# RWKV core: a unit's preparation begins two ticks sooner, with VectorE's part over more ticks

## The edit

The front's steps get ticks of their own: -2, -1, 0, 2, 3, 4, 5 in place of 0 to 5. VectorE's scan has a step of its own (tick 2), the key change the next (tick 3), then the added key, own key and `pr` (tick 4), then the scaled keys (tick 5). On the other engines the low-rank matmuls go from tick 0 to -2, ScalarE's tanh from 1 to -1, GpSimd's part from 2 to 0, and ScalarE's exponentials from 4 to 3. GpSimd's fetch of the next low-rank weights goes from tick 0 to tick 4. A negative tick lies in the unit before, so -2 is its tick 8.

```diff
-    FRONT, INNER, BACK, PERIOD = 6, 8, 18, 20
+    FRONT, INNER, BACK, PERIOD = (-2, -1, 0, 2, 3, 4, 5), range(6, 14), range(14, 32), 20
...
-                t = self.PERIOD * p + self.PERIOD // 2 * z
-                for part, n in (("front", self.FRONT), ("inner", self.INNER), ("back", self.BACK)):
-                    out += [(t + k, "back inner front".split().index(part), z, part, p, k) for k in range(n)]
-                    t += n
+                for part, at in (("front", self.FRONT), ("inner", self.INNER), ("back", self.BACK)):
+                    out += [(self.PERIOD * p + self.PERIOD // 2 * z + t, "back inner front".split().index(part), z, part, p, k)
+                            for k, t in enumerate(at)]
...
                 *net.vecs.up(("decay sum", p, z)))
+        elif k == 4:
             w.wait_ge(*net.pools.of(("rate", p, z)))
             e.tensor_scalar(kd, rate, 1.0, net.vc("k_a", p), ALU.subtract, ALU.mult).then_inc(*net.vecs.up(("key change", p, z)))
+        elif k == 5:
             w.wait_ge(*net.vecs.of(("key", p)))
...
-        elif k == 4:
             if p:
                 w.wait_ge(*net.sums.of(("lower", p - 1, z)))
...
-        elif k == 5:
+        elif k == 6:
             AR, BK = self.AR[z][b2], self.BK[z][b2]
...
-        if k == 0:
-            if z == 0 and 2 <= p + 1 < 8:
-                self.fetch(e, w, p + 1)
-        elif k == 2:
+        if k == 2:
...
-        elif k == 5 and p == 0 and z == 0:
-            net.bg_pool.go(e, w, 2)
+        elif k == 5:
+            if z == 0 and 2 <= p + 1 < 8:
+                self.fetch(e, w, p + 1)
+            if p == 0 and z == 0:
+                net.bg_pool.go(e, w, 2)
```

## What the kernel has to compute

```python
def _wkv7_scan(r, w, k, v, a, b, reverse):
    # S_t = S_{t-1} (diag(w_t) + a_t^T b_t) + v_t^T k_t,  y_t = S_t r_t
    ...
    k_dir = k32[None] * (1.0 + (a_h - 1.0) * heads(k_a.astype(f32)))
    b_dir = kk[None] * a_h
    y_f = _wkv7_scan(r32, decay_h[0], k_dir[0], v32, -kk, b_dir[0], reverse=False)
    y_b = _wkv7_scan(r32, decay_h[1], k_dir[1], v32, -kk, b_dir[1], reverse=True)
```

## Baseline

| what | value |
|---|---|
| time, median of 3 runs (range) | 3326.64 us (3324.23 to 3334.12) |
| profiled execution: time, span | 3324.26 us, 3322.6 us |
| busy, share of the span | PE 90%, PEld 70%, DVE 51%, ACT 31%, POOL 10% |
| mean granted TensorE clock | 0.942 |
| first and last start of the scan, L2320 | 140.6 us, 493.7 us |
| PE busy, granted clock, 303 to 326.5 us | 21.26 us, 1.00 |
| PE busy, granted clock, 326.5 to 350 us | 20.81 us, 0.78 |

### Profiler output for the unedited kernel

The page is one execution under the profiler, slowest core; times in us unless marked ns, Lnnn a source line. Parts: engine busy times, 40 slices in busy tenths (PEclk is TensorE's granted clock), DMA queues, the critical chain, the costliest instruction groups (busy, mean ns, idle before and its releaser), DMA issues. The chain is left out here.

```text
span 3322.6 us, 52444 instructions
## 1 busy us (share of the span) xinstructions
PE 2978.7 (90%) x22748; PEld 2340.6 (70%) x22748; DVE 1683.7 (51%) x3025; ACT 1025.9 (31%) x1662; POOL 344.8 (10%) x500
## 2 busy tenths in 40 slices
PE   6988987888899888879999789999899989888998
PEld 5777776432798743358787668787678867677998
DVE  5455554311676632157767457767433334335554
ACT  4333333211443521143122232222322223134443
POOL 0122322211000021100001010012000000000000
PEclk9989888899999889989999989999999999999999
DMA  6433224699776279935554025556223223203452
GB/s 259 165 109 116 96 74 170 273 413 413 275 248 212 96 292 408 416 150 181 176 174 166 33 78 184 171 194 235 77 86 103 97 76 114 76 13 134 171 184 96
DMA packets 114197, 581.74 MB, mean 175 GB/s; under 512 B 24112, under 2 KB 26672, under 8 KB 60976
## 3 DMA queue, kind: packets, MB, share of 16 engines
q1 hardware_dynamic: 66160, 449.96, 36.0%
q0 software_dynamic: 47808, 128.43, 11.4%
HBM read 671.63 MB, written 1.05 MB: 202 GB/s over the span
## 5 line engine op out<-in xcount | busy, mean ns | idle before, releaser
L356 PE MATMUL ps<-t,t 128*128 128x512 f32 (+1 forms) x3488 | 1222.4, 350 | 123.1 <-DVE t L561 52.9
L357 PE MATMUL ps<-t,t 128*128 128x512 f32 (+1 forms) x3488 | 1216.0, 349 | 0.0
L358 PE MATMUL ps<-t,t 128*128 128x512 f32 (+1 forms) x3488 | 1214.5, 348 | 0.0
L356 PEld LDWEIGHTS ps<-t,t 128*128 128x128 f32 x3488 | 672.0, 193 | 223.8 <-issue 57.2
L333 DVE TENSOR_TENSOR t<-t,t 128x1024 fp32r<-128x1024 f32 x448 | 549.3, 1237 | 455.6 <-ACT t L314 455.5
L358 PEld LDWEIGHTS ps<-t,t 128*128 128x128 f32 x3488 | 671.8, 193 | 86.4
L357 PEld LDWEIGHTS ps<-t,t 128*128 128x128 f32 x3488 | 673.0, 193 | 84.3
L314 ACT ACTIVATE t<-t 128x1024 fp32r<-128x1024 f32 x448 | 469.5, 1054 | 574.0 <-PE ps L358 564.6
L1499 PE MATMUL ps<-t,t 128*32 128x512 f32 x1504 | 229.1, 635 | 43.3 <-DMA t<-in_experts_dram,t 34.5
L1499 PEld LDWEIGHTS ps<-t,t 128*32 128x32 f32 x1504 | 56.9, 115 | 191.1 <-issue 117.4
L744 DVE SCALAR_TENSOR_TENSOR t<-t,t 128x1024 f32<-128x1024 f32 x144 | 176.9, 1228 | 14.5 <-DMA t<-in_wdot_dram 5.6
(11 more groups left out here) (320 smaller groups left out, 2964.3 us busy)
## 6 DMA issues: line engine op xcount, KB each, us to landing
t<-in_wall_dram SPq DMA_DIRECT2D x221, 1024.0 KB, 4.9
t<-in_experts_dram SPq DMA_DIRECT2D x192, 1024.0 KB, 13.1
t<-in_wdot_dram POOLq DMA_DIRECT2D x144, 512.0 KB, 4.1
t<-in_wmod_dram POOLq DMA_DIRECT2D x80, 512.0 KB, 5.6
t<-in_wmod_dram SPq DMA_DIRECT2D x16, 512.0 KB, 13.8
t<-in_wall_dram SPq DMA_DIRECT2D x10, 512.0 KB, 3.7
t<-in_lora_dram POOLq DMA_DIRECT2D x8, 512.0 KB, 6.5
t<-in_cond_dram POOLq DMA_DIRECT2D x4, 512.0 KB, 6.6
```

The costliest lines, as they stand in the source:

```text
L356: e.matmul(out, lh, rh, start=start, stop=False, **kw)
L357: e.matmul(out, lh, rl, start=False, stop=False, **kw)
L358: return e.matmul(out, ll, rh, start=False, stop=stop, **kw)
```

## Forecast, written ahead of the run

TensorE was taken to set the pace, about nine tenths busy between 200 and 480 us. The terms 8 + 21 - 4 gave 25 us if the clock holds, 4 if not; allowing for part, 3306 us, range 3294 to 3326.

## On the chip

Change in run time: -0.7%.

The changed kernel takes 3301.93 us (median of 5 runs, 3289.76 to 3302.59) against 3325.97 us of the kernel before (median of 5 runs). The ratio is 0.993, with a 95% interval of 0.9914 to 0.9946: some 24 us less. The profiled execution took 3301.93 us, with a span of 3300.3 us.

The account below looks back on a forecast made before the run.

Parts of the forecast that it names:

- the one that it leaned to: TensorE's clock holds because the wait at the solve gets too short for it to fall: 25 us saved in all.
- a stretch without such a wait stays at full clock: TensorE runs at half clock for some ten microseconds after the solve's wait for L2402, and at full clock without it.
- The wait at the solve: Solve L2155 waiting for VectorE's L2402: from 1.80 to about 0.7 us, as the scan can delay the previous state step.
- The new waits at the shared bank: Tick 8, bank 0: background transposes L657 wait for VectorE's L2384 and the key, about 0.9 us, net 0.5 per p.
- the 0.4 us: Saving claimed at the length matmuls' old place, set against the bank's new wait of about 0.9 us.
- 8 us for shorter waits: At the solve's wait for L2402: 1.1 us saved in each of seven p.
- 4 us for the bank: Loss from background transposes waiting at bank 0 in tick 8: 0.5 us per p.
- The clock's price: TensorE's half clock after the solve's wait: at most half could go, taken as 3 us per p, 21 us.
- the sum of 25 us: Whole saving if TensorE's clock holds: 8 + 21 - 4 us; 4 us if it does not.
- The way to a slower kernel: TensorE's clock still falls, and again at the bank's new waits, 3 us per p: about 3340 us; slower 0.08.

## Review

### Why the prediction was right, and where its terms were off

The prediction was 3306 us, in a range of 3294 to 3326, and the kernel took 3301.93 us. The main cause is the one that it leaned to: the granted clock of TensorE. Before the change, VectorE's burst of front operations left TensorE idle for 1.8 us once per pair of heads, and behind it TensorE ran at half clock (1.2 instead of 2.4 GHz) for 7 to 10 us. After the change that wait is 0.3 us, and the mean clock from 190 to 460 us is 0.99 instead of 0.89. The proof is the kernel of before with its wait left as long and filled with matmuls that nobody uses: it has the clock of 0.99 and a ratio of 0.9917 (0.9891 to 0.9942), the change 0.993 (0.9914 to 0.9946). So the change gains by the clock, and shorter waiting adds nothing that shows.

The prediction said that a stretch without such a wait stays at full clock. That holds only in part. Of the eight falls of the clock between 190 and 460 us in the kernel before, six came behind the 1.8 us wait. Two came behind another one, of 1.01 us, in which matmuls wait until ScalarE has copied the turned keys out of their PSUM bank; it comes about once per pair of heads, and the change leaves it as it is:

```profile
259.58 1.15 PE L2130 MATMUL ps<-t,t 64*64 64x64 f32 x32 [1.01 <-ACT t L2249]
```

```profile
250.00:260.00 10.00, 8.93 (x262) 1.00 0.50 188
260.00:270.00 10.00, 9.53 (x164) 0.66 0.01 3
```

One fall of this second kind is left in the changed kernel and one in the kernel with the filled wait.

Point by point:

- **The wait at the solve.** It was to fall from 1.8 to about 0.7 us, since the scan might delay the state update of the tick before. It fell to 0.3 us (10.8 us in six times before, 1.9 after); the scan fitted in at little cost, as TensorE waits for that state update only once, for 0.2 us.
- **The new waits at the shared bank.** The background work and the key-length matmuls now need the same PSUM bank at the same time. The waits were foreseen at the right places, 0.9 us per pair of heads, or 0.5 after 0.4 us saved at the matmuls' old place. Measured are 5.1 us at the background's transposes and 1.9 us at the length matmuls in six pairs, 1.2 us per pair. The 0.4 us was no saving: at the old place only the weight loads waited (2.8 us in six times before), and the matmuls themselves show no wait there.
- **The step that was off: 8 us for shorter waits less 4 us for the bank.** This net gain of 4 us isn't there. Two further shifts were left out. The transposes of a pair's output now wait for VectorE (3.2 us in six pairs). And the low-rank matmuls fill a wait of the inverse for ScalarE (5.6 us in six pairs before, none after); with the sooner start alone that wait is gone too, and with VectorE's spread alone it stays (5.6 us from 200 to 460 us). All listed waits of TensorE from 200 to 460 us add up to 26.5 us before and 29.0 us after. A pair of heads takes 47.1 us before (first to last scan, 353.1 us, over 7.5 pairs) and 43.5 us after (326.3 over 7.5), so 5.5 pairs fall into the stretch before and 6.0 after, and each waits 4.8 us in both kernels. What the wait of 1.8 us lost came back in other waits, none of the new ones above 0.9 us.
- **The clock's price.** It was taken as 3 us per pair and 21 us in seven. Since the waiting per pair is unchanged, the clock stands for the whole 47.1 less 43.5, 3.6 us per pair and about 25 us in seven. From 190 to 460 us TensorE was at half clock for some 61 us before and 7 us after, as its mean clock in short stretches gives it. The kernel of before with its wait filled, where VectorE's burst is as long and only TensorE's idleness is gone, comes to the same 43.5 us per pair (326.6 us over 7.5). The clock's price was 4 us too low and the saving by shorter waits 4 us too high. The two errors cancelled, and that the sum of 25 us came so near to the measured 24 is luck in that part.
- **Which half of the change matters.** The sooner start alone, with VectorE's burst left together, is 1.0011 (0.9992 to 1.003) of the time before: the 1.8 us wait and the half clock stay. VectorE's spread alone, at the old start, is 0.9952 (0.9936 to 0.9968), with a wait of 0.9 us and a clock of 0.95. The scan's earlier tick, which the sooner start makes possible, cuts the wait further; that it brings the rest is the difference between the runs and was not run alone.

The way to a slower kernel, a second fall of the clock at the bank's new waits, did not come: those are at most 0.85 us each, and the clock falls once between 190 and 460 us in the changed kernel, just before 260 us, behind the wait of 1.01 us that the kernel before has too. By the prediction's own terms (3326.6 less 4, and 21 more) it would have given 3344 rather than about 3340 us.

The Trainium skill, "TensorE: Matmul & The Clock Gate", Part 1 (the HAM clock gate), says that the gate passes half or all of the clock's pulses according to how busy the engine has been. The traces here agree: 1.00 ahead of the 1.80 us wait that ends at 330.03 us and 0.50 behind it, and 1.00 from 318 to 324 us where the same wait was filled with matmuls.

Left open is why some waits of 0.9 to 1.0 us are followed by a fall and others are not. The changed kernel has seven waits for that copy by ScalarE, of about 1.0 us each, from 200 to 480 us and one such fall; the kernel before has six and two falls. With VectorE's spread alone, equal waits of 0.88 us at the solve had the clock fall behind four of them and hold behind three. Why the change left one fall of two behind the waits of 1.01 us is open as well, so not all of the 3.6 us per pair can be put down to the 1.8 us wait itself. No run isolated this.

### What to carry to other kernels

Where a profile shows the granted clock of TensorE below 1.00 in a busy stretch, look for the longest wait just ahead of each fall: its price is the half-speed work behind it as much as its own length. Here taking apart one burst of four small VectorE operations gave 3.6 us per pair of heads, twice the wait of 1.8 us behind it, though the sum of waiting stayed the same: it lay in several shorter waits instead. Before a schedule is rebuilt, a few matmuls that nobody reads, put into the wait, tell in one run what the clock alone is worth.

### What the runs showed of the hardware

- Between 190 and 460 us, each wait of 1.8 us at TensorE was followed by a half clock for 7 to 10 us although the engine was busy from the first microsecond of that stretch on: after the wait that ended at 330.03 us in the kernel before, the clock is 0.50 in every stretch of 2 us up to 340 us, with TensorE busy for 1.74 to 2.00 us of each.
- Matmuls whose results nobody reads kept the clock up: 2.18 us of them in each of seven waits, in a kernel otherwise as before, took some 0.8% off the time, with a mean clock of 0.99 instead of 0.89 from 190 to 460 us.
- Waits of the same length did not all do the same: of six of 1.01 us for ScalarE in the kernel before, two were followed by a fall of the clock, and of seven of 0.88 us with VectorE's spread alone, four were.
